# Narrow projections of one token-mixer input joined into one 280-column product, and probability transposes moved ahead of the gate block

### Which function is being tuned?

```python
def token_mixer(h, w_in, kv_norm_g, w_uk, w_uv, conv_w, a_log, dt_bias, dn_norm_g, w_br_att, w_br_dn, w_out):
    proj = h @ w_in
    # widths: 1024, 256, 512, 64, 8, 3072, 8, 8, 1024, 2048
    (q_att, c_kv, q_idx, k_idx, w_idx, qkv, a, b, z, gates) = jnp.split(proj, SPLITS, axis=-1)
    c_kv = rms_norm_2(c_kv, kv_norm_g)
    y_att = dsa_attention(q_att, c_kv, q_idx, k_idx, w_idx * INDEX_SCALE, w_uk, w_uv)  # 64 best keys of each query
    y_dn = gated_deltanet(qkv, a, b, z, conv_w, a_log, dt_bias, dn_norm_g)
    gates = jax.nn.sigmoid(gates)
    g_att, g_dn = gates[..., :D_MODEL], gates[..., D_MODEL:]
    merged = g_att * (y_att @ w_br_att) + g_dn * (y_dn @ w_br_dn)
    return merged @ w_out

# inside gated_deltanet
beta = jax.nn.sigmoid(b)
g = -jnp.exp(a_log) * jax.nn.softplus(a + dt_bias)
```

### What was edited?

The index weights (8 columns) and the delta gates (16 columns) join the latents in one product of 280 columns; the two narrow sets are loaded into the same ring slot by two loads of 32- and 64-byte rows. The index keys get a product of their own behind the index queries. The ring has one chunk less, so the first expert loads are issued in another order. The transposed latents move ahead of the index scores; keys and values are projected into other PSUM banks with other waits. In the attention groups the transposes of the probabilities (`att_turn`) stand ahead of each gate block, the value product behind it; ScalarE squares k and q between the groups. Several hand-overs wait for a half or for one k-tile and not for the whole: the first normalized rows (`BY_HALF`), the feed-forward input, the attention output projection's input, and h1. The unused products that keep TensorE busy are re-cut: 12 in place of 36 at the start, 14 and 23 at two new places, and 64 columns twice as often in place of 128 columns.

```diff
-        C_CKV = add_chunk(wide(w_in, AT_CKV, LAT), n=LAT)
-        C_KW = add_chunk(wide(w_in, AT_KW, 72), n=72)
+        NARROW = LAT + IH + 2 * NH
+        C_CKV = add_chunk(wide(w_in, AT_CKV, LAT), n=NARROW)
         C_QI = add_chunk(wide(w_in, AT_QI))
+        C_KI = add_chunk(wide(w_in, AT_KW, IDH), n=IDH)
...
-        C_AB = add_chunk(wide(w_in, AT_AB, 16), n=16)
...
+            if n == C_CKV:
+                with nc.allow_non_contiguous_dma(reason="rows of 32 and 64 bytes of the narrow projections"):
+                    sp.dma_start(dst[:, :, LAT:LAT + IH], wide(w_in, AT_KW + IDH, IH)).then_inc(S["x_loaded"], 16)
+                    sp.dma_start(dst[:, :, LAT + IH:], wide(w_in, AT_AB, 2 * NH)).then_inc(S["x_loaded"], 16)
+                dst = dst[:, :, 0:LAT]
...
             sp.wait_ge(S["chunk_done"], N_SECOND - 3)
+            load_matrix(1, 1, 0)
+            sp.wait_ge(S["chunk_done"], N_SECOND - 2)
             load_matrix(1, 1, 1)
-            sp.wait_ge(S["chunk_done"], N_SECOND - 2)
-            load_matrix(1, 1, 2)
             sp.wait_ge(S["mixed_ready"], 2)
             load_matrix(0, 0, 0)
             sp.wait_ge(S["chunk_done"], N_SECOND - 1)
+            load_matrix(1, 1, 2)
+            sp.wait_ge(S["chunk_done"], N_SECOND)
             load_matrix(0, 0, 2)
-            sp.wait_ge(S["chunk_done"], N_SECOND)
-            load_matrix(1, 1, 0)
...
-            for _ in range(36):
-                pe.matmul(ps[0:32, 7, 0:32], ident[:, 0:32], ident[:, 0:32], start=True, stop=True)
+            def small_products(n, b):
+
+                for _ in range(n):
+                    pe.matmul(ps[0:32, b, 0:32], ident[:, 0:32], ident[:, 0:32], start=True, stop=True)
+
+            small_products(12, 7)
             pe.wait_ge(S["rows_scaled"], 2)
-            turn_rows(xn, (0, 1, 2, 3), "turned")
-
-            pe.wait_ge(S["turned_copied"], 4)
+            turn_rows(xn, (0, 1, 2, 3), "turned", BY_HALF)
+
             pe.wait_ge(S["alpha_loaded"], 80)
             for k in range(KD):
+                if k % 4 == 0:
+                    pe.wait_ge(S["turned_copied"], 2 + k // 2)
...
+            pe.wait_ge(*after("x2_ready", 2))
+            small_products(23, 0)
...
-            pe.wait_ge(S["h1_ready"], 8)
             ring_wait(pe, C_CKV)
+            pe.wait_ge(S["x_loaded"], 48)
+            narrow = chunk(C_CKV)[:, 0:KD * NARROW].rearrange("p (k c) -> p k c", k=KD)
             for j in range(NT):
                 for k in range(KD):
-                    m = pe.matmul(ps[:, 0, j * LAT:(j + 1) * LAT], h1T[:, k, j * P:(j + 1) * P],
-                                  chunk(C_CKV)[:, k * LAT:(k + 1) * LAT], start=(k == 0), stop=(k == KD - 1))
+                    if j == 0:
+                        pe.wait_ge(*((S["h1_ready"], k + 1) if k < 4 else after("h1b_ready", k - 3)))
+                    m = pe.matmul(ps[:, j, 0:NARROW], h1T[:, k, j * P:(j + 1) * P], narrow[:, k, :], start=(k == 0), stop=(k == KD - 1))
             m.then_inc(S["chunk_done"], 1)
             ada_turn(2, 3)
-            ring_wait(pe, C_KW)
-            kw = chunk(C_KW)[:, 0:KD * 72].rearrange("p (k c) -> p k c", k=KD)
-            for k in range(KD):
-                pe.matmul(ps[0:IDH, 1, 0:T], kw[:, k, 0:IDH], h1T[:, k, :], start=(k == 0), stop=(k == KD - 1))
-            for j in range(NT):
-                for k in range(KD):
-                    m = pe.matmul(ps[:, 2, j * IH:(j + 1) * IH], h1T[:, k, j * P:(j + 1) * P], kw[:, k, IDH:72],
-                                  start=(k == 0), stop=(k == KD - 1))
-            m.then_inc(S["chunk_done"], 1)
             ring_wait(pe, C_QI)
             project_cols(C_QI, (4, 5), act=h1T)
+            ring_wait(pe, C_KI)
+            ki = chunk(C_KI)[:, 0:KD * IDH].rearrange("p (k c) -> p k c", k=KD)
+            for k in range(KD):
+                m = pe.matmul(ps[0:IDH, 2, 0:T], ki[:, k, :], h1T[:, k, :], start=(k == 0), stop=(k == KD - 1))
+            m.then_inc(S["chunk_done"], 1)
+            pe.wait_ge(S["ckv_ready"], 2)
+            pe.wait_ge(S["widx_ready"], 2)
+            for c in range(2):
+                for j in range(NT):
+                    m = pe.transpose(ps[:, 0, c * T + j * P:c * T + (j + 1) * P], ckv[:, j, c * P:(c + 1) * P], ident)
+            m.then_inc(S["ckv_turned"], 1)
...
-            pe.wait_ge(S["qatt_ready"], 2)
+            pe.wait_ge(S["rel_ready"], 8)
             for h in range(AH):
                 for c in range(2):
-                    m = pe.matmul(ps[:, h // 2, (h % 2) * T:(h % 2 + 1) * T], uk[:, 2 * h + c, :], ckvT[:, c, :], start=(c == 0), stop=(c == 1))
+                    m = pe.matmul(ps[:, 4 + h // 2, (h % 2) * T:(h % 2 + 1) * T], uk[:, 2 * h + c, :], ckvT[:, c, :], start=(c == 0), stop=(c == 1))
...
-            pe.wait_ge(S["kh_ready"], 2)
+            pe.wait_ge(S["qatt_ready"], 2)
...
-            pe.wait_ge(S["rel_ready"], 8)
+            pe.wait_ge(S["kh_ready"], 2)
             for i in range(6):
                 ring_wait(pe, C_QKVD[i])
...
-            def att_out(n):
+            def att_turn(n):
                 j, g = GROUPS[n]
                 pe.wait_ge(S["att_prob"], n + 1)
...
                 m.then_inc(S["att_turned"], 1)
+
+            def att_out(n):
+                j, g = GROUPS[n]
                 pe.wait_ge(S["att_probT"], n + 1)
...
             for n in range(4):
                 if n + 1 < 4:
                     att_scores(n + 1)
+                att_turn(n)
                 for k in range(KD):
                     m = pe.matmul(ps[:, 6 + n // 2, (n % 2) * T:(n % 2 + 1) * T], chunk8(C_GA[1])[:, k, n * P:(n + 1) * P], h1T[:, k, :],
                                   start=(k == 0), stop=(k == KD - 1))
                 if n == 3:
                     m.then_inc(S["chunk_done"], 1)
                 att_out(n)
-
-            ring_wait(pe, C_AB)
-            ab = chunk(C_AB)[:, 0:KD * 16].rearrange("p (k c) -> p k c", k=KD)
-            pe.wait_ge(S["att_masked"], 4)
-            for j in range(NT):
-                for k in range(KD):
-                    m = pe.matmul(ps[:, 0, j * 16:(j + 1) * 16], h1T[:, k, j * P:(j + 1) * P], ab[:, k, :], start=(k == 0), stop=(k == KD - 1))
-            m.then_inc(S["chunk_done"], 1)
...
-                    pe.matmul(ps[:, b, 0:P], ident, ident, start=True, stop=True)
-
-            keep_warm(5, 6)
+                    pe.matmul(ps[:, b, 0:64], ident, ident[:, 0:64], start=True, stop=True)
+
+            keep_warm(10, 6)
...
+                if n == 3:
+                    act.activation(k_sq, kT, ACT.Square).then_inc(made("l2_sq"), 1)
...
+            act.activation(q_sq, qT, ACT.Square).then_inc(made("l2_sq"), 1)
             gate_a(1, 6)
```

More of the change, by code:

```diff
@@ L118, in build_program @@
         cols = sb("cols", [P, NCOLS])
-        small = sb("small", [P, 384])
+        small = sb("small", [P, 416])
         ps = ctx.enter_context(nc.psum_tensor("ps", [P, 8, HALF], F32))
@@ L271, in build_program @@
         widx = small[:, 88:104]
+        ab_rows = small[:, 384:416].rearrange("p (j c) -> p j c", j=NT)
         best = small[:, 104:112]
@@ L336, in build_program @@
         gt_row2 = unit(3, 1024)
+        BY_HALF = ((0, 0), (1, 0), (0, 1), (1, 1))
         STEPS = {}
@@ L343, in build_program @@
             ("down_parts", (("down_done", NPAIR - 1), ("part_done", 7))),
-            ("x2_sums", (("down_sums", NPAIR), ("u_sums", 2), ("x2_ready", 2))),
+            ("x2_sums", (("down_sums", NPAIR), ("u_sums", 2), ("x2_ready", 2), ("h1b_ready", 4))),
             ("pool_tables", (("vr_tables", 8), ("down_tables", 4 * NPAIR), ("x2_part", 3))),
@@ L483, in _, with turn_rows @@
         def _(pe):
-            def turn_rows(src, banks, done):
-                for j in range(NT):
[L487 to L491, removed]
+            def turn_rows(src, banks, done, order=((0, 0), (0, 1), (1, 0), (1, 1))):
+                for j, kk in order:
+                    for q in range(4):
+                        m = pe.transpose(ps[:, banks[2 * j + kk], q * P:(q + 1) * P],
+                                         src[:, j, (4 * kk + q) * P:(4 * kk + q + 1) * P], ident)
+                    m.then_inc(S[done] if done in S else made(done), 1)
             def project_cols(n, banks, act):
@@ L499, in project_cols, with project_rows @@
                 m.then_inc(S["chunk_done"], 1)
-            def project_rows(n, banks, act):
+            def project_rows(n, banks, act, ready=None):
                 for j in range(NT):
+                    if ready is not None:
+                        pe.wait_ge(S[ready], 2 * j + 2)
                     for k in range(KD):
@@ L620, in _ @@
             gla_inter(2, False)
+            small_products(14, 0)
             gla_inter(3, True)
@@ L644, in _ @@
             turn_rows(y_rows, (0, 1, 5, 6), "y_turned")
-            pe.wait_ge(S["yT_ready"], 4)
             ring_wait(pe, C_GO[0])
-            project_rows(C_GO[0], (2, 4), yT)
```

(41 more changed lines are left out.)

10 lines of the change are left out of this document (2 added, 8 removed).

### Where does the old version spend its time?

How to read it: one execution, slowest core, us unless ns; L and a number is a source line. 1 busy time by engine, 2 the same in 40 slices (tenths; PEclk the granted TensorE clock), 3 DMA queues, 4 the chain that set the end, 5 groups by cost and what they waited for, 6 DMA issues and landing times.

```text
span 1366.2 us, 21656 instructions
## 1 busy us (share of the span) xinstructions
PE 1185.4 (87%) x8814; PEld 831.6 (61%) x8815; DVE 425.7 (31%) x936; ACT 241.4 (18%) x515; POOL 147.3 (11%) x76
## 2 busy tenths in 40 slices
PE   7998999999989999999999999985876766885773
PEld 5646588886458878888779987543533333442331
DVE  2113133334751713532535312422221212122143
ACT  1302022211011111243121200211111111111112
POOL 0540020001840000001441000000000000000020
PEclk9999999999999999999999999998999889997886
DMA  9339746743545353315130058479999999599993
GB/s 323 124 123 358 258 147 224 275 154 123 185 166 165 110 201 124 125 62 185 62 124 1 1 188 371 154 306 423 428 427 429 428 429 424 243 429 428 428 430 156
DMA packets 71866, 332.69 MB, mean 244 GB/s; under 512 B 8433, under 2 KB 9585, under 8 KB 56578
## 3 DMA queue, kind: packets, MB, share of 16 engines
q1 hardware_dynamic: 71810, 331.88, 61.8%
HBM read 330.82 MB, written 1.05 MB: 243 GB/s over the span
## 4 chain that ended last, share of the span: by engine, by line
PE 72%; DMA 15%; issue 5%; DVE 4%; ACT 2%; PEld 1%; PEldq 1%; SPq 0%; POOL 0%; DVEq 0%; ACTq 0%
PE ps L497 18%; DMA main<-in_w_up 14%; PE ps L663 11%; PE ps L1113 7%; PE ps L687 4%; PE ps L505 4%; PE ps L544 4%; PE ps L1128 2%; PE ps L1018 2%; PE ps L1103 2%; PE ps L937 1%; PE ps L946 1%; PE ps L882 1%; PE ps L832 1%; DMA main<-in_l_gla_w_out 1%
## 5 line engine op out<-in xcount | busy, mean ns | idle before, releaser
L1113 PE MATMUL ps<-main 128*32 128x256 f32 x2176 | 162.8, 465 | 114.5 <-DMA main<-in_w_up 79.6
L497 PE MATMUL ps<-main 128*128 128x256 f32 x1088 | 240.5, 384 | 0.2 <-DVE main L1476 0.2
L497 PEld LDWEIGHTS ps<-main 128*128 128x128 f32 x1088 | 208.5, 192 | 32.6 <-issue 3.8
L1113 PEld LDWEIGHTS ps<-main 128*32 128x32 f32 x2176 | 86.6, 133 | 190.7 <-DMA main<-in_w_up 88.2
L663 PE MATMUL ps<-main 128*128 128x256 f32 x704 | 152.8, 380 | 1.3 <-DVE main L1476 1.3
L663 PEld LDWEIGHTS ps<-main 128*128 128x128 f32 x704 | 133.6, 190 | 20.2 <-DVE main L1476 1.5
L1968 DVE TENSOR_TENSOR main<-main,ps 64x256 f32<-64x256 f32 x34 | 14.4, 423 | 233.9 <-ACT main L1417 233.9
L1559 DVE SCALAR_TENSOR_TENSOR main<-ps,cols,main 128x255 f32<-128x255 f32 (+1 forms) x88 | 38.4, 478 | 96.8 <-ACT main L1255 93.7
L1128 PE MATMUL ps<-main 128*32 128x256 f32 x1088 | 65.8, 381 | 1.8 <-ACT main L1423 0.9
L687 PE MATMUL ps<-main 128*128 128x512 f32 x154 | 66.5, 593 | 0.8 <-DVE small L1589 0.8
L1417 ACT ACTIVATE main<-ps 64x256 f32<-64x256 f32 x34 | 12.8, 375 | 262.7 <-PE ps L1113 262.7
(11 more groups left out here) (369 smaller groups left out, 1344.2 us busy)
## 6 DMA issues: line engine op xcount, KB each, us to landing
main<-in_w_up SPq DMA_DIRECT2D x32, 2048.0 KB, 28.4
main<-in_w_gate SPq DMA_DIRECT2D x32, 2048.0 KB, 23.9
main<-in_w_down SPq DMA_DIRECT2D x32, 2048.0 KB, 32.8
main<-in_w_in SPq DMA_DIRECT2D x15, 2048.0 KB, 7.9
main<-in_w_ada SPq DMA_DIRECT2D x12, 2048.0 KB, 9.9
main<-in_l_ffn_w_up SPq DMA_DIRECT2D x22, 1024.0 KB, 4.9
main<-in_l_gla_w_in SPq DMA_DIRECT2D x6, 2048.0 KB, 13.7
main<-in_l_ffn_w_down SPq DMA_DIRECT2D x11, 1024.0 KB, 4.9
```

The lines of the kernel that those rows point to most:

```text
L497: m = pe.matmul(ps[:, banks[m4 // 2], (m4 % 2) * T:(m4 % 2) * T + T], chunk8(n)[:, k, m4 * P:(m4 + 1) * P], act[:, k, :], start=(k == 0), ...
L1113: m = pe.matmul(ps[q * SLOTS:(q + 1) * SLOTS, 5, 0:T], xsel[s][:, k, :], w, start=(k == 0), stop=(k == KD - 1))
```

### What were the times without the change?

| quantity | value |
| --- | --- |
| median of 3 runs | 1373.3 us (1365.87 to 1378.11) |
| profiled execution, own time and span | 1368.05 us, 1366.2 us |
| granted TensorE clock, mean over the span | 0.951 of full |
| TensorE matmul busy | 1185.4 us, 87% of the span |
| VectorE, ScalarE, GpSimd busy | 425.7, 241.4, 147.3 us |
| share of the chain that ended last | PE 72%, DMA 15%, issue 5%, DVE 4%, ACT 2% |
| on the chain at 14.24 us, line 1476, four copies of turned rows on VectorE | 2.50 us |
| on the chain at 170.40 us, the same line, ahead of the feed-forward part | 2.50 us |
| granted clock 423 to 427 us, 427 to 431 us, 590 to 620 us | 0.62, 0.95, 1.00 |
| delta gates' weights (64 KB in rows of 64 bytes), issue to landing | 2.2 us |
| first load behind the first expert, issued at | 896.24 us |

### What was expected?

TensorE was taken to bound the kernel up to about 890 us, with the experts behind it at the rate of their loads. Terms of 3.0 + 1.6 + 1.6 + 0.5 + 3.3 + 5.8 + 2.2 = 18.0 us, cut to 16.5, gave 1357 us (1347 to 1367).

### Faster or slower?

The edit saved 1.1% of the run time.

| | before | changed |
| --- | --- | --- |
| median | 1372.56 us (1365.87 to 1378.11, 4 runs) | 1358.49 us (1351.42 to 1359.92, 4 runs) |
| ratio | | 0.9891, 95% interval 0.9843 to 0.9939 |
| span of the traced execution | 1366.2 us | 1349.6 us |
| granted TensorE clock, mean | 0.951 | 0.959 |
| TensorE matmul busy | 1185.4 us | 1174.8 us |

The change made the kernel 14.1 us faster (1.1%, by the interval 0.6 to 1.6%); forecast were 16.3 (1373.3 to 1357). The traced execution is the shortest of the changed kernel's, 1351.4 us. A second trace of the same code, taken beside the experiments, has a span of 1356.7 us, and there the median was 1357.33 us (ratio 0.9893, 0.9870 to 0.9916).

A forecast was written before the change was run, and what follows sets the result against it.

The forecast's parts named there:

- Narrow products: Index weights' 8-column product goes, 3.7 us, less 0.7 for wider latents: 3.0 net; the attention's delta gates' product goes, 3.6.
- Clock behind them: Index queries behind the narrow product: 15.75 us where the same shape takes 14.08, clock 0.62; 1.6 us expected back.
- Order in the attention: Attention groups: four waits for turned probabilities go, two of 0.7 and two of 1.1 us; part of 6.3, cut to 5.8.
- The case for "slower": Attention groups: TensorE waits for each softmax, clock about 0.6 for 30 us, costing 20 us and more: 1380 us; chance 0.03.
- Other banks and waits for keys and values: Keys and values: other banks and waits take away waits of 1.2 and 2.1 us, 3.3 in the sum.
- h1 by tiles: Ahead of the latents: waiting for each k-tile of h1 hides 1.6 us.
- index keys behind the queries: Index projections: the keys hide the queries' copy but need one of their own; 0.5 us saved.
- Copies by half: At the start and ahead of the feed-forward part: about 1.1 us saved of each 2.50 us row, 2.2 in all.
- Unused products re-cut: Fewer starting products and re-cut warming products: expected to change nothing.
- The tail follows the first expert: Expert part: the first expert releases the first of the loads, so microseconds saved ahead of it move the whole tail.
- The order of the expert loads: Expert part: the new order of expert loads was expected to change nothing.
- The sum: Whole kernel: terms sum to 18.0 us, taken as 16.5 since small terms tend to be given back; 1357 us.

### Why was the prediction right, and which of its steps missed?

**What made the kernel faster.** The measured outcome, 1358.5 us against 1372.6, comes from the stretch between the transposes of x and the delta part's z projection, which fell from 263.4 to 244.0 us of TensorE's time in the traces, and from a lead of 2.9 us ahead of it. Its main pieces are two narrow products that went (7.2 us), a fall of the clock behind each of them (3.5 us), waits for turned probabilities (3.6 us) and waits of keys and values (3.3 us). When three parts of the change were undone together (two narrow products put back as unused ones, the probabilities' transposes behind the gate blocks, the old banks and waits of keys and values), that stretch took 259.8 us and the whole kernel had the time of before: ratio 0.9999 (0.9972 to 1.0026).

**Narrow products, forecast 3.0 net for the index weights and 3.6 for the gates.** Right in the trace. A set of 16 float32 products took 3.64 to 3.74 us, whether it had 8, 16 or 128 columns, and 24 more columns on the latents cost 0.54 us. Put back alone, the two sets cost 7.8 us in the stretch, some clock included, but the whole kernel took 1359.2 us, hardly more than the changed one.

**Clock behind them, forecast 1.6 us at one place.** The size was right there (15.75 to 13.98 us), the reason half right: with the 8-column product put back alone the queries took 14.06 us in two traces; with the 64-row index keys ahead of it as well they took 15.75 again, in one trace, at a granted clock of 0.63 in their first 4 us, so mostly at the lower of its two levels (1.2 and 2.4 GHz). A second such place was missed: the sums of squares behind the 16-column product took 3.61 us and now 1.92, another 1.7 us, which the trace of before showed as a clock of 0.53 from 621.8 to 625.4 us. With a 16-column set put back they took 3.14, 3.48 and 1.92 us in three traces, with sets of 128 columns 1.92 us at a clock of 1.00 in one, so the columns are a likely cause and not a shown one.

**Order in the attention, forecast as part of 5.8 us.** Right, slightly small. With the transposes back behind the gate blocks the stretch took 4.1 us more; with the gates' product gone and a new wait of 0.78 us the attention gained 6.7 us. The softmax was ready nearly in time: it cost one wait of 0.33 us. The case for "slower", a wait for softmax in each group and a low clock for 30 us, did not arise: the granted clock was 1.00 from 574.9 to 601 us.

**Other banks and waits for keys and values, forecast 3.3 us; h1 by tiles, 1.6; index keys behind the queries, 0.5.** Right in the traces: the idle times of 1.21 and 2.12 us are gone, the latents start 1.77 us behind the transposes instead of 3.56, and the wait ahead of the index scores is 0.49 us instead of 1.11. Of these only the first was undone in a run, and there together with others: the waits of 1.21 and 2.12 us came back.

**Copies by half, forecast 2.2 us.** The lead was 1.3 us at the first projection. At the feed-forward part it was 3.9 us, but only 0.7 of that is the shorter wait (1.27 to 0.61 us); an issue gap of 1.6 us had moved to where TensorE waited anyway. By the transposes of x 2.9 us were left. This term came near by things that were not in it, and that is luck.

**Unused products re-cut, forecast "nothing". This step failed, twice over.** First, twice as many products of half the columns are no neutral cut: the three sets took 1.28, 1.50 and 2.00 us before and 2.34, 2.79 and 3.74 us now, since a product of 64 columns took as long as one of 128. That is 4.1 us more, and between the z projection and the first expert 3.8 us of the lead were given back. In a second trace of the changed kernel the clock also fell there (0.50 to 0.67), the first expert's product took 6.56 us instead of 3.66, and its start moved from 866.5 to 874.0 us, 4.9 us of that in the delta part. With 128-column products, and their number made up elsewhere, the kernel took 1348.4 us (ratio 0.9839 against 0.9893), 9 us less. Of these 9 us the traces account for 2.8, as in that kernel's trace the clock fell in the last set as well (3.32 us); the rest fits the falls that reach into the first expert in five of eight traces with 64 columns and in none of three with 128, but that is argued from single traces.

Second, the number of these products decides where TensorE's loop over the experts lies in its instruction stream. 19 products fewer, either in the routing part or ahead of the transposes of x, gave 1506 and 1507 us: 124 instruction loads of 16 KB instead of 43, and issue gaps of 3 to 12 us in the loop. Behind 960 us, in the loop, one of these kernels had 77 such loads and the changed kernel none. With the number kept, the same 128-column products gave 43 loads again. The re-cut makes up exactly for the 32 narrow products that went, so it was a part of the change with a large bearing on the outcome.

The Trainium skill, "Runtime: NRT & Kernel Launch", section "Instruction fetch mechanics", says that instructions come in blocks of 16 KiB and that a taken branch to a target outside the current window of two pages forces a load before execution goes on. The traces agree in the size of a load (2.03 MB in 124) and in kind. At which places the loop would stay loaded no run here shows beyond the counts tried: 38 matmuls and 38 weight loads fewer brought the loads, 64 and 64 more did not. That the merge without any such padding would have taken 1500 us was not run; the nearest kernel, 19 products short, did.

**The tail follows the first expert, taken as given.** Right within 4 us: from the end of the first expert's product the kernels with 43 instruction loads needed 475.7 to 479.4 us. The lead of 18.5 us at the first expert was 16.6 at the end of the traced execution. The order of the expert loads, forecast "nothing", was not put back by itself; these tails leave it no more than 2 us either way (477.5 us before).

**The sum.** Forecast were 18.0 us, cut to 16.5. The traces have a lead of 22.3 us at the z projection: 1.7 of the 4.3 us above the sum are the missed second fall of the clock, 0.9 the attention, 0.7 the lead ahead of the stretch, and the rest small. Then 3.8 us were given back up to the first expert and 1.9 behind it, which leaves 16.6 in the first pair of traces; the second trace of the changed kernel, 7.1 us longer, would leave 9.5, and the medians, 14.1, lie between. The time fell near the forecast because missed terms of opposite sign, more won in front and more lost ahead of the experts, nearly cancelled. What stays open is why the clock falls at different places in executions of the same code; the Trainium skill, "TensorE: Matmul & The Clock Gate", section "What's actually happening", likewise reports for the start of a kernel that the number of slow products differs between runs of the same code, and two traces of this one, further in, agree (3.66 and 6.56 us for the first expert's product). Also open, and the weakest point of this account: kernels with the two narrow sets put back were not measurably slower as a whole (1359.2 and 1356.2 us), though their traces show 7.8 and 8.1 us more between the transposes and the z projection, and their mean granted clock was higher (0.957 and 0.960, against 0.949 to 0.953).

### What carries over to other kernels?

A float32 product of a few columns costs as much as one of 128 under the same 128-column weights, so try a narrow projection as extra columns in a neighbour's product (24 columns cost 0.54 us here, the two sets 7.2 in the trace), and check what stands behind narrow work for a lower granted clock. Removing instructions ahead of a loop moves the loop in the instruction stream: compare the instruction-load count and the issue share on the page before and after, and if they jump, pad where the engine waits anyway. Fill gaps with wide unused products in the number needed and not with twice as many narrow ones. Size parts of a few microseconds on an undisturbed stretch of the traces, but do not take such a part for a gain of the whole kernel until whole times show it.

### What did the runs show of the hardware?

- 19 products (38 matmuls and 38 weight loads) fewer ahead of a loop raised the instruction loads from 43 (0.70 MB) to 124 (2.03 MB) and the time from 1357 to 1506 us. 64 matmuls and 64 weight loads more, in four kernels, left it at 43 loads. None of the nine traces with 43 loads has one behind 960 us; a trace with 124 has 77 there.
- 16 float32 products (32 recorded matmuls) with 8, 16 or 128 columns took 3.64 to 3.74 us, and so did 32 matmuls with 64 columns (3.74 us).
- 1024 rows of 64 bytes landed 2.2 us after issue when the queues were idle; the two narrow loads ahead of the latents' weights delayed nothing that the trace shows.
- With 12 unused products at the start instead of 36, the first 16 transposes took 3.68 us instead of 2.62, while the record of the granted clock read 1.00 in both: what slowed them is not shown.
